# The long convolution's DFT with 512 points at half-integer frequencies, folded into even and odd tokens

**Profile.** One profiled execution on the slowest core, in us unless ns is written; L12 is line 12 of the kernel. 1 busy time (PEld: TensorE's weight loads), 2 busy tenths in 40 slices (PEclk: granted clock), 3 DMA queues, 4 the chain that ended last, 5 costly groups with the idle time before them and its releaser, 6 DMA issues.

```text
span 2688.0 us, 34072 instructions
## 1 busy us (share of the span) xinstructions
PE 2668.3 (99%) x13338; PEld 2252.0 (84%) x13338; DVE 1874.8 (70%) x2733; ACT 1324.9 (49%) x1882; POOL 29.1 (1%) x58
## 2 busy tenths in 40 slices
PE   9999999999999999999999999999999999999998
PEld 7888888888888888888888888878888888888886
DVE  7878888777776875545554577778587657765775
ACT  5168775544445544344434466544464434443443
POOL 0000000000000000000000000000000000000000
PEclk9999999999999999999999999999999999999999
DMA  9974778888885886555555555544555555555553
GB/s 382 409 290 157 265 247 320 276 275 304 292 277 188 309 322 204 195 189 189 193 191 193 183 190 188 172 143 153 190 189 189 195 191 190 188 192 188 189 195 118
DMA packets 161896, 598.62 MB, mean 223 GB/s; under 512 B 18183, under 2 KB 18440, under 8 KB 160456
## 3 DMA queue, kind: packets, MB, share of 16 engines
q1 hardware_dynamic: 155400, 566.81, 61.6%
q0 software_dynamic: 6336, 29.64, 2.9%
HBM read 592.17 MB, written 4.21 MB: 222 GB/s over the span
## 4 chain that ended last, share of the span: by engine, by line
PE 91%; DVE 4%; DMA 2%; ACT 2%; issue 1%; POOL 0%; DVEq 0%
PE PS L748 90%; DVE W L2078 1%; DMA W<-in_w_in 1%; DVE WL L2052 1%; DMA W<-in_ada_first 1%; ACT WH L1394 1%; PE PS L1171 0%; DVE TT L2052 0%; PE PS L967 0%; ACT TT L1644 0%; ACT L1617 0%; DVE XB L2052 0%; PE PS L1269 0%; PE PS L1135 0%; DVE G L2058 0%
## 5 line engine op out<-in xcount | busy, mean ns | idle before, releaser
L2052 DVE TENSOR_TENSOR WL<-W,WH 128x1024 fp32r<-128x1024 f32 x876 | 1067.3, 1223 | 627.8 <-ACT WH L1394 621.1
L1394 ACT ACTIVATE WH<-W 128x1024 fp32r<-128x1024 f32 x876 | 924.1, 1057 | 809.0 <-PE PS L748 740.2
L748 PE MATMUL PS<-XA,WH 128*128 128x512 f32 (+1 forms) x2576 | 811.2, 393 | 2.7 <-DVE XA L2052 2.1
L748 PE MATMUL PS<-WH,XA 128*128 128x512 f32 (+1 forms) x2528 | 786.7, 389 | 0.3
L748 PE MATMUL PS<-WH,XB 128*128 128x512 f32 x1952 | 611.0, 391 | 0.0
L748 PEld LDWEIGHTS PS<-XA,WL 128*128 128x128 f32 x2512 | 472.5, 188 | 105.4 <-issue 0.7
L748 PEld LDWEIGHTS PS<-WH,XA 128*128 128x128 f32 x2528 | 473.3, 188 | 98.2 <-DVE XA L2052 1.9
L748 PE MATMUL PS<-XA,WL 128*128 128x256 f32 x2512 | 503.6, 278 | 0.0
L748 PE MATMUL PS<-WL,XA 128*128 128x512 f32 (+1 forms) x1264 | 489.4, 387 | 0.0
L748 PEld LDWEIGHTS PS<-WH,XB 128*128 128x128 f32 x1952 | 366.4, 188 | 75.8
L748 PEld LDWEIGHTS PS<-XA,WH 128*128 128x128 f32 x2576 | 399.4, 189 | 5.7 <-issue 3.7
(11 more groups left out here) (240 smaller groups left out, 1368.2 us busy)
## 6 DMA issues: line engine op xcount, KB each, us to landing
W<-in_w_ffn_in SPq DMA_DIRECT2D x176, 512.0 KB, 3.8
W<-in_w_up SPq DMA_DIRECT2D x176, 512.0 KB, 4.0
W<-in_w_in SPq DMA_DIRECT2D x136, 512.0 KB, 4.3
W<-in_ada SPq DMA_DIRECT2D x128, 512.0 KB, 5.4
W<-in_w_ffn_out SPq DMA_DIRECT2D x88, 512.0 KB, 3.6
W<-in_w_down SPq DMA_DIRECT2D x88, 512.0 KB, 4.1
W<-in_ada_first SPq DMA_DIRECT2D x64, 512.0 KB, 8.2
W<-in_w_mix SPq DMA_DIRECT2D x64, 512.0 KB, 5.4
```

The costliest lines, as they stand in the source:

```text
L748: return e.matmul(o, l, r, start=start, stop=stop, skip_group_check=True)
L1394: return e.activation(o, a, ACT.Copy)
L2052: return e.tensor_tensor(o, a, b, op)
```

**Timings so far.**

| | us |
|---|---|
| median of 3 runs | 2694.59 |
| lowest, highest of them | 2691.22, 2695.15 |
| the profiled execution, own time | 2689.82 |
| its span, first to last instruction | 2688.0 |
| PE busy | 2668.3 (99%) |
| DVE busy | 1874.8 (70%) |
| ACT busy | 1324.9 (49%) |

**Task.**

```python
def _bidir_long_conv(u, k2, bias):
    L = u.shape[1]
    n = 2 * L
    uf = jnp.fft.rfft(u.astype(jnp.float32), n=n, axis=1)
    kf = jnp.fft.rfft(k2, n=n, axis=0)
    y = jnp.fft.irfft(uf * kf[None], n=n, axis=1)[:, :L]
    return (y + u.astype(jnp.float32) * bias.astype(jnp.float32)).astype(u.dtype)
```

**Modification.** The DFT gets 512 points at the frequencies k + 1/2, k from 0 to 255. With these the frequency 256 - f has, over the even tokens, the same cosine as f, and over the odd tokens its negative (the sines the other way round). So one matmul over the 128 even tokens and one over the 128 odd tokens, for 128 frequencies only, give both halves: even plus odd is the lower half, even minus odd the upper one. The two no longer add up in PSUM; ACT copies the even spectrum out, and DVE forms the difference and the sum with the odd one, which it reads from PSUM (a "fold"). The same is done for the filter and for `u`. The tables for the DFT are half as large, and the tokens of the filter's window and features, and of `u` in its transposes, are taken in the order even, odd. The inverse DFT has its size and its place.

```diff
+FOLDS = {3: 1, 5: 3, 8: 5, 10: 7}
...
-    CS = G3[:, 0:1024].rearrange("p (a b f) -> p a b f", a=2, b=2)
+    CS = G3[:, 0:512].rearrange("p (a b f) -> p a b f", a=2, b=2)
...
                 if t == 6:
                     w.wait_ge(*cp["x", 7])
-                    w.wait_ge(*sl["kf", 7])
+                    w.wait_ge(*fv["kf", 7])
...
             for n in range(8):
-                ch, a, f = n // 4, n // 2 % 2, n % 2
-                b, old = misc.take(("kf", n), sl, ("kf", n))
+                ch, a, odd = n // 4, n // 2 % 2, n % 2
+                b, old = misc.take(("kf", n), fv if odd else sl, ("kf", n))
                 w.wait_ge(*old)
                 w.wait_ge(*fv["d", 2 * ch + 1])
                 w.wait_ge(*loaded["cs"]["cs"])
-                for tb in range(2):
-                    m = mul(b, CS[:, a, tb, f * P:(f + 1) * P], pq[:, a, tb, ch * 512:(ch + 1) * 512], tb == 0, tb == 1)
-                m.then_inc(*flp(("kf", n)))
+                mul(b, CS[:, a, odd, :], pq[:, a, odd, chunk(ch)], True, True).then_inc(*flp(("kf", n)))
                 yield
...
-            for tb in range(2):
-                m = e.transpose(b[:, tb * P:(tb + 1) * P], UT[:, j, tb * P:(tb + 1) * P], IDN[:, :])
+            for odd in range(2):
+                m = e.transpose(b[:, odd * P:(odd + 1) * P], UT[:, j, :].rearrange("p (m a) -> p a m", a=2)[:, odd, :], IDN[:, :])
...
         def spectrum():
             for ch in range(2):
-                for f in range(2):
-                    for a in range(2):
-                        b, old = misc.take(("uf", ch, f, a), ufa, (ch, f, a))
+                w.wait_ge(*loaded["dft"]["dft"])
+                w.wait_ge(*cp["ut", 4 * ch + 3])
+                for a in range(2):
+                    for odd in range(2):
+                        b, old = misc.take(("uf", ch, a, odd), hv if odd else ufa, ("fold", ch, a) if odd else (ch, a))
                         w.wait_ge(*old)
-                        w.wait_ge(*loaded["dft"]["dft"])
-                        w.wait_ge(*cp["ut", 4 * ch + 3])
-                        for tb in range(2):
-                            m = mul(b, dft_b[:, a, tb, f * P:(f + 1) * P], utok[:, tb, ch * 512:(ch + 1) * 512],
-                                    tb == 0, tb == 1)
-                        m.then_inc(*ufp((ch, f, a)))
-                    yield
+                        mul(b, dft_b[:, a, odd, :], utok[:, odd, chunk(ch)], True, True).then_inc(*ufp((ch, a, odd)))
+                yield
+                yield
...
             for n in range(8):
-                ch, a, f = n // 4, n // 2 % 2, n % 2
-                w.wait_ge(*flp["kf", n])
-                copy(kf[:, a, f, ch * 512:(ch + 1) * 512], BANK["kf", n]).then_inc(*sl(("kf", n)))
+                ch, a, odd = n // 4, n // 2 % 2, n % 2
+                if not odd:
+                    w.wait_ge(*flp["kf", n])
+                    copy(kf[:, a, 0, chunk(ch)], BANK["kf", n]).then_inc(*sl(("kf", n)))
                 yield
...
             for ch in range(2):
-                for f in range(2):
-                    for a in range(2):
-                        w.wait_ge(*ufp[ch, f, a])
-                        copy(UF[:, a, f, ch * 512:(ch + 1) * 512], BANK["uf", ch, f, a]).then_inc(*ufa((ch, f, a)))
-                    yield
+                for a in range(2):
+                    w.wait_ge(*ufp[ch, a, 0])
+                    copy(UF[:, a, 0, chunk(ch)], BANK["uf", ch, a, 0]).then_inc(*ufa((ch, a)))
+                yield
+                yield
...
+        def fold(n):
+
+            ch, a = n // 4, n // 2 % 2
+            even, out = kf[:, a, 0, chunk(ch)], kf[:, a, 1, chunk(ch)]
+            w.wait_ge(*sl["kf", n - 1])
+            w.wait_ge(*flp["kf", n])
+            tt(out, even, BANK["kf", n], ALU.subtract).then_inc(*fv())
+            w.wait_ge(*fv.last())
+            tt(even, even, BANK["kf", n], ALU.add).then_inc(*fv(("kf", n)))
+
...
             entry(n)
+            if n in FOLDS:
+                fold(FOLDS[n])
...
             for ch in range(2):
-                c = slice(ch * 512, (ch + 1) * 512)
+                c = chunk(ch)
+                for a in range(2):
+                    w.wait_ge(*ufa[ch, a])
+                    w.wait_ge(*ufp[ch, a, 1])
+                    tt(UF[:, a, 1, c], UF[:, a, 0, c], BANK["uf", ch, a, 1], ALU.subtract).then_inc(*hv())
+                    w.wait_ge(*hv.last())
+                    tt(UF[:, a, 0, c], UF[:, a, 0, c], BANK["uf", ch, a, 1], ALU.add).then_inc(*hv(("fold", ch, a)))
                 for f in range(2):
                     ur, vv, kr, ki = UF[:, 0, f, c], UF[:, 1, f, c], KF[:, 0, f, c], KF[:, 1, f, c]
-                    w.wait_ge(*ufa[ch, f, 1])
```

More of the change, by code:

```diff
@@ L540, in _program @@
     KN = G2[:, 2048:4096].rearrange("p (h n) -> p h n", h=8)
-    dft_b = G2[:, 2048:3072].rearrange("p (a b f) -> p a b f", a=2, b=2)
+    dft_b = G2[:, 2048:2560].rearrange("p (a b f) -> p a b f", a=2, b=2)
     idft_b = G2[:, 3072:4096].rearrange("p (a b f) -> p a b f", a=2, b=2)
@@ L2986, in constants @@
     f64 = np.float64
-    n = 2 * S - 1
     t = np.arange(S, dtype=f64)
-    f = np.arange(S, dtype=f64)
-    ang = 2 * np.pi * ((t[:, None] * f[None, :]) % n) / n
-    dft = np.stack([np.cos(ang), np.sin(ang)]).reshape(2, 2, P, S).transpose(2, 0, 1, 3)
-    wf = np.where(f == 0, 1.0, 2.0)[:, None] / n
-    idft = np.stack([wf * np.cos(ang.T), -wf * np.sin(ang.T)]).reshape(2, 2, P, S).transpose(2, 0, 1, 3)
+    f = np.arange(P, dtype=f64) + 0.5
+    order = np.concatenate([np.arange(0, S, 2), np.arange(1, S, 2)])
+    ang = 2 * np.pi * (t[:, None] * f[None, :]) / (2 * S)
+    dft = np.stack([np.cos(ang), np.sin(ang)])[:, order].reshape(2, 2, P, P).transpose(2, 0, 1, 3)
+    half = np.stack([np.cos(ang.T), -np.sin(ang.T)]) / S
+    idft = np.stack([half, half * (-1.0) ** t], axis=1).transpose(2, 0, 1, 3)
     f32 = np.float32
@@ L3002, in constants @@
     win = np.exp(-(lin[:, None] * deltas[None, :]).astype(f64)) + 0.05
-    window = win.reshape(2, P, 1024).transpose(1, 0, 2)
+    window = win[order].reshape(2, P, 1024).transpose(1, 0, 2)
     inv = (1.0 / (f32(10000.0) ** (np.arange(0, 64, 2, dtype=f32) / f32(64)))).astype(f32)
@@ L3010, in constants @@
     mask = np.where((k > q) & (k <= q + P), 0.0, -1e30)
-    out = {"dft": dft, "idft": idft, "zT": z.T, "window": window, "rope": rope, "mask": mask, "ident": np.eye(P)}
+    out = {"dft": dft, "idft": idft, "zT": z[order].T, "window": window, "rope": rope, "mask": mask, "ident": np.eye(P)}
     return {k: np.ascontiguousarray(v.astype(f32)) for k, v in out.items()}
```

**After the run.** The edit hardly moved the run time (+0.19%).

| | before | after |
|---|---|---|
| median, us (20 runs each) | 2693.68 | 2698.27 |
| lowest to highest | 2689.85 to 2695.46 | 2695.82 to 2699.87 |
| profiled execution, span | 2688.0 | 2697.7 |

The changed kernel takes 1.0019 times as long, 95% interval 1.0014 to 1.0025: 4.6 us more by the medians, where +2.8 us were forecast, and 2698.3 where 2697.4. That is inside the forecast's band of 0.2%, but the small total hides that one of its four parts has the wrong sign and another is right only in some executions.

A forecast was written before the change was run, and what follows sets the result against it. It took DVE's chain and what DVE waits for, not PE, as the bound at both places. Front -0.6, stage of x0 +2.2, clock +1.2, turns 0: +2.8 us, forecast 2697.4 us, eight-in-ten range 2689 to 2703.

The forecast's parts named there:

- the forecast's band of 0.2%: Whole kernel: time within 0.2% (5.4 us) of before, given 0.65; slower 0.25, faster 0.10.
- What bounds the kernel: At both places losing matmuls, DVE and what it waits for set the time, not PE, despite PE's 99% busy.
- two supports: PE's waits for DVE just behind the two places: 2.1 us at 125.32 and 0.5 us at the start of "mix".
- Rival 1: Whole kernel: PE is the bound, each removed matmul counts, 13.8 us gained, 2680.8 us; chance 0.06, milder form 2690.5, 0.10.
- Part 1, the front: Front: halved DFT table makes a weight land earlier, 0.6 us gained, DVE's 5.5 us of folds hidden; bound all 5.5 us.
- the cover: Front: DVE's 5.2 us of landing waits before 60 us hide nearly all 5.5 us of folds while DMA engines stay supplied.
- Rival 2: Front: folds release buffers late, DMA engines run dry, a weight lands up to 5.5 us later, 2702.9 us; chance 0.12.
- Part 2, the stage of x0: Stage of x0: products late by 1.0, 0.6, 2.8, 2.2 us through DVE's chain; 2.2 us lost, bounds 0 to 3.7.
- Part 3, PE's clock: At "mix": PE idles 9 us, its clock drops to 1.2 GHz, 1.2 us lost, bounds 0 to 3.
- Part 4, the turns of u: Turns of u reading every second float32: 0 us taken; doubled, they would cost 1.8 us.
- Rival 3: Front: PE's clock falls there too, first tiles start some 3.8 us later, 2701.2 us; chance 0.06.
- The sum: Whole kernel: +2.8 us on the profiled 2689.82 gives 2692.6; median 4.8 us higher, so 2697.4 us.

The follow-up runs named there:

- e5_before_order: Kernel before, with ScalarE's high parts ahead of the squares of y and VectorE's sums of squares later in the stage of x0: 2692.26 beside 2693.71 us, ratio 0.9994.
- e1_front_old: Changed kernel with the front's filter spectrum unfolded again (16 matmuls, eight ScalarE copies, 512 KB table, no folds): 2694.41 us beside 2692.77 before, ratio 1.0008.
- e2_x0_old: Changed kernel with the spectrum of u in the stage of x0 unfolded again, front as changed: 2695.45 us beside 2692.77 before, ratio 1.0011.
- e11_changed_again: Changed kernel itself measured and traced once more, nothing altered: ratio to before 1.0015, median 3.5 us over before.
- e3_order: Changed kernel with only another order in the stage of x0, ScalarE's high parts before the squares of y, VectorE's sums later: 2690.19 us, ratio to before 0.9992.
- e6_dve_alone: Changed kernel with the front's spectrum unfolded and eight idle VectorE operations at the places of the folds: ratio to before 1.0009, median 3.5 us over before.
- e7_no_folds: Changed kernel without the front's folds, ScalarE copying all eight banks (filter's spectrum unfolded, so another output): ratio to before 1.0005, median 0.4 us over before.
- e9_dve_twice: Changed kernel with the front's spectrum unfolded and 16 idle VectorE operations at the places of the folds: ratio to before 1.0024, median 7.1 us over before.
- e10_dve_later: Changed kernel with the front's spectrum unfolded and eight idle VectorE operations behind later ring entries (11, 12, 14, 15): ratio to before 1.0007, median 2.3 us over before.
- e8_late_folds: Changed kernel with high parts before squares in the stage of x0, filter's spectrum stored unfolded and folded after reloading: 2685.77 beside 2693.71 us before, ratio 0.9969.

**Why the prediction was right, and where it was wrong.**

**What bounds the kernel** was read rightly: 13.8 us of matmuls went and nothing was gained. One of its two supports was misread, though. PE's waits before add up to 6.3 us, not 5.3 (2.1, 1.3, 1.1, 1.1, 0.5 and 0.2), and the one of 0.5 us stands at 1948.73, a hundred us behind the start of "mix", where PE has no recorded wait before. That DVE's chain nevertheless ends with PE's there is known from `e5_before_order` only. Rival 1, PE as the bound, is ruled out by `e1_front_old` and `e2_x0_old`. The Trainium skill, "Perfetto Trace Analysis", Identifying the Most-Contended Engine, calls the engine of the highest occupancy the most contended, and for TensorE's headroom takes MFU and the weight loads' busy share in place of the matmuls'; its next section, Optimization Strategy, sends the reader to the gaps and to what ended them. Here the shares alone mislead (PE has 99% and PEld 83% or 84% in all these traces), and the gaps agree for the front only, where 2.1 us stood at row kt 12: at "mix" there was no gap to find.

**Part 1, the front: wrong, in its sign.** -0.6 us was forecast; it is 2 to 3 us of loss (by the medians `e2_x0_old` less before is 2.7; the changed kernel less `e1_front_old` is 4.6 - 1.6 = 3.0 and, by `e11_changed_again`, 3.5 - 1.6 = 1.9). The numbers of its terms held: a fold takes 1.41 us, the table has 256 KB. The step that failed is the cover, "DVE waits for landings anyway: 5.2 us in 8 waits", with "two or three loads of the ring still under way" at the worst point. The waits were indeed used up, but they lie at 33 to 50 us and the folds from 28 on. An early fold delays the release of a buffer, and the load that this release starts goes out late: ten of them took 18.4 us in place of 13.2. Time on an engine that feeds a saturated queue is covered by its waits only if the queue does not run dry in between; from 30 to 40 us the rate fell from 412 to 336 GB/s. Rival 2 had this mechanism, with up to 5.5 us and a chance of 0.12; it came true at about half of that price.

**Part 2, the stage of x0: right at every step**: late by 1.0, 0.6, 2.8, 2.2 us at the four products, 2.2 at `attended`, 2.2 at "mix", in both traces of the changed kernel. That the stage's chain goes through ACT was shown by `e3_order`.

**Part 3, PE's clock: 0 in the two traces of the changed kernel and 1.6 us in two others, where +1.2 was forecast.** The prediction put one idle time of 9 us at "mix". It overlooked that the turns of `y2`, one matmul earlier, need banks that DVE's `inverse` of blocks 3 and 4 frees. So the idle time came in pieces, 3.46, 1.10 and 1.27 us in the rows above, 5.8 us in all, and the clock fell behind the first:

```profile
1844.00:1850.00 6.00, 4.01 (x16) 3.49 (x17) 4.44 (x9) 3.00 (x5) 0.00 (x0) 0.65 0.22 82
1850.00:1854.00 4.00, 4.00 (x17) 3.40 (x17) 3.80 (x8) 0.00 (x0) 0.00 (x0) 0.67 0.72 240
1854.00:1862.00 8.00, 6.73 (x34) 5.48 (x34) 6.36 (x14) 6.14 (x12) 0.00 (x0) 1.00 0.22 77
```

These are windows of the changed kernel, PEclk third from the end. PE did the last matmul of x0 partly at 1.2 GHz, used up its lead by that, and had 2.4 GHz again when "mix" began. The slower clock fell into slack, and "mix" began when DVE was ready. In the six other traces with this stage in its first order (`e1_front_old`, `e6_dve_alone`, `e7_no_folds`, `e9_dve_twice`, `e10_dve_later`, `e11_changed_again`) PE's wait at "mix" is between 1.27 and 2.74 us, and "mix" begins 70.44 to 70.46 us after the turn of u in all six. But in `e7_no_folds` and `e6_dve_alone`, those with the longest waits there (2.74 and 2.41 us), the clock came back during `x0` 7 and fell again just after "mix" had begun. The same four us from its start in `e7_no_folds`, `e6_dve_alone` and the changed kernel:

```profile
1854.00:1858.00 4.00, 4.00 (x12) 3.09 (x11) 3.86 (x9) 2.06 (x4) 0.00 (x0) 0.57 0.37 126
```

```profile
1859.00:1863.00 4.00, 4.00 (x13) 3.01 (x13) 3.86 (x9) 2.18 (x4) 0.00 (x0) 0.63 0.38 131
```

```profile
1859.00:1863.00 4.00, 3.95 (x19) 3.31 (x20) 3.86 (x9) 2.96 (x6) 0.00 (x0) 1.00 0.39 131
```

That is paid in full: from the turn of u to the end of the trace it is 910.7 us in these two and 909.1 to 909.2 in the other five. So the term was there, of the size forecast, in two executions of seven; how often it comes in executions that left no trace is not known. Its step that failed is the path, one long wait at "mix" in place of three short ones. The Trainium skill, "TensorE: Matmul & The Clock Gate", Part 1, was right that the clock falls; whether this costs time depends on whether the slow matmuls have slack behind them.

**Part 4, the turns of u: right, 0.** The next record after a turn of two comes 0.22 us later as before, and `e2_x0_old` has its stage at 68.26 us.

**Rival 3** also had its sign in the trace, a PEclk of 0.83 from 30 to 40 us, without its effect: the first tiles begin at 42.42, as before, and `e6_dve_alone` has 1.00 there and a late row kt 12 too.

**The sum** was -0.6 + 2.2 + 1.2 + 0 = +2.8. The runs give some 2 to 3 for the front, 2.2 for the stage and between 0 and 1.6 for the clock, against a total of 4.6. That the total was off by 1.8 us only is partly luck: the front's error is some 3 us, and a clock term that often does not come stood against it. The step from the profiled execution to the median, 4.8 us in the forecast, is 3.9 us with 20 runs (2693.68 - 2689.82), and it lies in the front: the profiled execution of before had an early one (row kt 12 at 125.3, turn of u at 1781.1; `e5_before_order`, with the same front and almost the same stage, has 127.7 and 1784.8), while from the turn of u to the end they take 906.9 and 907.1 us.

**What to carry to other kernels.**

Where two engines' chains end within half a microsecond of each other, work moved from one to the other is lost time until the second chain is shortened too; then both gains come at once. Look for the second chain's slack in its order first: here squares and a table load ahead of what another engine waited for were worth 8 us in the changed kernel, and nothing that could be told in the kernel before. And an engine that releases the buffers of a saturated load queue has less free time than its waits add up to: extra work is better placed in another stage where it is hidden, as in `e8_late_folds`. And a rate or a row of one trace should be compared with several traces before it is put down to a change.

**What was not expected of the hardware.**

Switching the table of ScalarE took 1.28 us, and the next operation began 0.02 us behind it (1827.60 + 1.28 = 1828.88, then 1828.90). The Trainium skill, "ScalarE: Activation LUTs", What ACT_TABLE_LOAD costs, adds a drain of some 1.4 us; the trace shows none here.
The stage of x0 repeats to 0.04 us over seven traces of different kernels, also with another clock inside it, and so does the stretch from there to the end but for the clock at "mix" (1.6 us); the front, with the DMA engines saturated, varies by 2 to 3 us for one and the same kernel. A few tenths can be read from a single trace in the former, and not in the latter.
After the same waits of PE at the turns of `y2`, 3.44 and 1.10 us, the granted clock took a different course in two executions. In `e7_no_folds` the second wait ends at 1841.2 us, the clock is 1.00 again from 1844 on, and it falls once more at "mix". In `e11_changed_again` the second wait ends at 1843.6, the clock is still 0.61 from 1848 to 1850, and then stays at 1.00. On this hung 1.6 us of the time.
